# A 384-byte constant table moved behind three large tiles in SBUF

**Profiler page.** The page is one execution under the profiler, slowest core; times in us unless marked ns, Lnnn a source line. Parts: engine busy times, 40 slices in busy tenths (PEclk is TensorE's granted clock), DMA queues, the critical chain, the costliest instruction groups (busy, mean ns, idle before and its releaser), DMA issues.

```text
span 1585.0 us, 22469 instructions
## 1 busy us (share of the span) xinstructions
PE 1504.4 (95%) x8952; PEld 1197.7 (76%) x8952; DVE 1161.3 (73%) x1425; ACT 787.4 (50%) x927; POOL 64.0 (4%) x49
## 2 busy tenths in 40 slices
PE   4999999989999999998999999799999999999993
PEld 2667877768888888886688768578888888888883
DVE  4779866666666665546678765579999999999994
ACT  3534246242222222224542464577777777777774
POOL 8200000000000000000000000110000000000002
PEclk8999998989999999999999999999999999999996
DMA  9453211435656664531211005299999999999975
GB/s 350 145 199 108 81 41 54 161 132 187 186 185 186 186 196 145 188 109 53 66 47 52 27 28 180 95 366 410 411 397 400 399 399 389 390 398 399 398 274 172
DMA packets 94599, 340.33 MB, mean 215 GB/s; under 512 B 10016, under 2 KB 14240, under 8 KB 91808
## 3 DMA queue, kind: packets, MB, share of 16 engines
q1 hardware_dynamic: 92192, 330.51, 57.2%
q0 software_dynamic: 2304, 8.39, 1.4%
HBM read 316.84 MB, written 22.02 MB: 214 GB/s over the span
## 4 chain that ended last, share of the span: by engine, by line
PE 89%; DVE 4%; DMA 3%; ACT 2%; issue 1%; SPq 0%; POOL 0%; POOLq 0%; ACTq 0%; DVEq 0%
PE ps L648 34%; PE ps L1219 10%; PE ps L1221 10%; PE ps L1220 10%; PE ps L951 2%; PE ps L979 2%; DMA scr<-in_ada 1%; DVE scr L1715 1%; PE ps L963 1%; PE ps L806 1%; PE ps L798 1%; PE ps L661 1%; PE ps L1061 1%; PE ps L1062 1%; PE ps L1063 1%
## 5 line engine op out<-in xcount | busy, mean ns | idle before, releaser
L1712 DVE TENSOR_TENSOR wlm<-rawm,hlo 128x2048 fp32r<-128x2048 f32 x120 | 274.8, 2290 | 21.5 <-ACT hlo L1329 20.2
L1260 ACT ACTIVATE whi<-raw 128x1024 fp32r<-128x1024 f32 (+1 forms) x112 | 123.2, 1103 | 311.0 <-PE ps L648 261.9
L1329 ACT ACTIVATE hlo<-rawm 128x2048 fp32r<-128x2048 f32 x120 | 230.1, 1919 | 70.5 <-PE ps L1221 69.2
L648 PE MATMUL ps<-hhi,whi 128*128 128x512 f32 x624 | 253.6, 406 | 1.9 <-DVE wlo L1722 1.9
L1722 DVE TENSOR_TENSOR wlo<-raw,whi 128x1024 fp32r<-128x1024 f32 (+1 forms) x112 | 144.9, 1294 | 149.1 <-ACT whi L1260 146.8
L648 PE MATMUL ps<-hlo,whi 128*128 128x512 f32 x624 | 245.1, 393 | 0.0
L648 PE MATMUL ps<-hhi,wlo 128*128 128x512 f32 x624 | 245.0, 393 | 0.0
L1220 PE MATMUL ps<-wlm,xgh 128*128 128x512 f32 x480 | 186.8, 389 | 0.0
L1712 DVE TENSOR_TENSOR wlm<-rawm,whm 128x2048 fp32r<-128x2048 f32 x60 | 137.5, 2291 | 27.5 <-ACT whm L1329 27.5
L648 PEld LDWEIGHTS ps<-hhi,whi 128*128 128x128 f32 x624 | 118.2, 189 | 38.8 <-issue 12.3
L1219 PE MATMUL ps<-hlo,xgh 128*128 128x512 f32 x360 | 141.6, 393 | 0.6 <-issue 0.6
(11 more groups left out here) (323 smaller groups left out, 2514.9 us busy)
## 6 DMA issues: line engine op xcount, KB each, us to landing
rawm<-in_wm SPq DMA_DIRECT2D x360, 512.0 KB, 8.0
raw<-in_w SPq DMA_DIRECT2D x96, 512.0 KB, 3.6
adah<-in_ada SPq DMA_DIRECT2D x56, 512.0 KB, 4.4
scr<-in_ada SPq DMA_DIRECT2D x20, 1024.0 KB, 6.5
raw<-in_w SPq DMA_DIRECT2D x16, 704.0 KB, 4.3
xs<-scr SPq DMA_DIRECT2D x15, 512.0 KB, 5.3
ys<-yb SPq DMA_DIRECT2D x15, 512.0 KB, 8.9
xg<-xs SPq DMA_DIRECT2D x14, 512.0 KB, 7.2
```

The lines of the kernel that those rows point to most:

```text
L648: ins = pe.matmul(ps[:, b, :], a, r[:, k0 + k, :], start=(start and first and k == ks[0] and n == 0), stop=(stop and last and k == ks[-1] ...
L1260: act.activation(whi[:, slot, 0:width], raw[:, slot, 0:width], ACT.Copy).then_inc(sem("hi_ready"), 1)
L1329: act.activation(hi_pair(q), raw_pair(q), ACT.Copy).then_inc(sem("him_ready"), 1)
L1712: return dve.tensor_tensor(out, a, b, op)
```

**Old kernel.**

| | before |
|---|---|
| median of 3 runs | 1586.28 us (1585.83 to 1587.15) |
| profiled execution, its own time | 1587.15 us |
| span in the profile | 1585.0 us |
| TensorE matmul busy | 1504.4 us (95%) |
| VectorE busy | 1161.3 us (73%) |
| ScalarE busy | 787.4 us (50%) |
| mean granted TensorE clock | 0.97 |
| share of TensorE in the chain that ended last | 89% |

**Reference program.**

```python
def modulate(x, g, shift, scale):
    return rmsnorm(x, g) * (1.0 + scale[:, None, :]) + shift[:, None, :]

for l in range(DEPTH):
    mod = jnp.einsum('bd,kde->kbe', c_act, ada_w[l]) + ada_b[l][:, None, :]
    sh1, sc1, gt1 = jnp.split(mod[0], 3, axis=-1)
    sh2, sc2, gt2 = jnp.split(mod[1], 3, axis=-1)
    h = modulate(x, norm_mix_g[l], sh1, sc1)
    y = token_mixer(h, cos, sin, w_in[l], ...)
    x = x + gt1[:, None, :] * y
    h = modulate(x, norm_ffn_g[l], sh2, sc2)
    f = swiglu(h, ...) if l % 2 == 0 else moe_ffn(h, ...)
    x = x + gt2[:, None, :] * f
return rmsnorm(x, final_norm_g)
```

**Patch.** The declaration of mod is moved from ahead of x to behind hlo. The tiles are packed in the order of declaration, so x, hhi (with sq2 over it) and hlo each start 384 bytes a partition earlier, and mod itself starts 49,152 bytes later. What is declared before mod (cst, par, cact) and behind hlo (sclg, small, and all others) stays where it was. No instruction, wait, transfer or shape is changed.

```diff
@@ -195,7 +195,6 @@
         cst = sb("cst", [N_CONST])
         par = sb("par", [N_PAR])
         cact = sb("cact", [DC])
-        mod = sb("mod", [96])
         x = sb("x", [DC, S])
         with ExitStack() as room:
             hhi = sb("hhi", [DC, S], F32R, stack=room)
@@ -203,6 +202,7 @@
             sq2 = sb("sq2", [DC, S], stack=room)
             ctx.enter_context(room.pop_all())
         hlo = sb("hlo", [DC, S], F32R)
+        mod = sb("mod", [96])
         sclg = sb("sclg", [4, DC])
         small = sb("small", [224])
         cosb = sb("cosb", [S])
```

**Effect.** New time over old: 1.0085, so slower.

| | before | after |
|---|---|---|
| median of 6 runs each | 1586.00 us (1580.29 to 1587.15) | 1598.72 us (1589.73 to 1600.58) |
| ratio, 95% interval | | 1.0085 (1.0064 to 1.0104) |
| span in the profile | 1585.0 us | 1591.2 us |
| TensorE matmul busy | 1504.4 us | 1514.1 us |
| at the lower clock level (1.2 GHz), whole trace | 97 us | 90 us |

The kernel is slower by 0.85%, clear of the noise. Instructions and their order on every engine are the same. Executions of one kernel differ with their mean granted clock, so equal clocks are compared here: at 0.971 five executions of the kernel before took 1586.01 to 1586.50 us, and seven of the changed kernel 1597.86 to 1600.58 us. The two profiled spans are only 6.2 us apart.

A forecast was written before the change was run, and what follows sets the result against it. The prediction took TensorE to bound nearly the whole span. With nothing removed and nothing added, it summed to 0.0 us on 1586.3 us and forecast 1586.3 us, range 1584.6 to 1588.4.

The forecast's parts named there:

- TensorE bounds the kernel where the change acts: Dense feed-forward stretch and expert stage: TensorE busy 357.3 of 360 us and 514.3 of 516 us, bounding nearly the whole span.
- nothing is removed or added: Whole kernel: the change removes and adds no instruction, wait or byte, so 0.0 us on 1586.3 us.
- The sum: Whole kernel: nothing removed, nothing added, leaving only whether a duration hangs on a start address; 0.0 us expected.
- The step that failed: Convolution taps: slices start 4 bytes further on each, 510 and 509 elements take 750 and 746 ns, no jump between offsets.
- equal subtractions from hlo and from whm: Expert stage: the same subtraction takes 2290 ns from hlo and 2291 ns from whm, tens of kilobytes apart.
- 0.07: Whole kernel: the chance the prediction gave to a slower time.
- The rival named in the prediction: Matmuls reading hhi or hlo: a changed start costs each of 3,312 some 3 to 4 ns, about 1598 us; slower 0.07.

**Why the prediction was wrong.**

The prediction was 1586.3 us with a range up to 1588.4, and 0.90 on no change. The kernel took 1598.72 us, 0.85% more.

The main cause: moving mod put hhi and hlo, the tiles that TensorE streams, 128 bytes modulo 256 away from the tiles that its weights are loaded from. The 512-column matmuls in such a sequence then follow each other further apart: 232.3 instead of 227.7 ns from start to start in the gate and up projections, at a granted clock of 1.00 in both, and 229.5 instead of 227.4 ns in the expert stage. Over the 4,153 steps compared in the four stages that are slower this adds up to 13.2 us on a TensorE that is nearly always busy. It is shown from both sides. With everything from x on moved by the same 384 bytes, hhi and hlo starting where they do after the change, the kernel took 1585.40 us with a step of 227.7 ns. With hhi and hlo in their old place and only what stands behind them moved by 128 bytes, it took 1596.37 us with 232.3 ns. The kernel before took 1583.28 us beside these two.

Point by point:

- That TensorE bounds the kernel where the change acts was right. It stayed busy for 190.0 of 190 us in a stretch of gate and up projections and got through 790 instead of 804 matmuls of 512 columns.
- That nothing is removed or added was right as to instructions and bytes, and useless as to time. The sum set the change in duration to 0.0 us, and this was the term that was wrong: it measured 3.6 to 4.6 ns on each step between matmuls that stream hhi or hlo in the mixers and the gate and up projections, and 2.1 ns on average in the expert stage, 13.2 us together.
- The step that failed is the one that carried this zero: VectorE's convolution taps, whose output slices start 4 bytes further on each time and take 750 and 746 ns, were read as if they spoke for TensorE. They spoke for VectorE, and for VectorE it was true: its subtraction from the moved tile kept its 2290 ns. For TensorE what counted was how its streamed tile lies to its weight tile, and no row of another engine has such a pair in it.
- The other piece of evidence, equal subtractions from hlo and from whm, was rightly discounted in the prediction itself: tiles a multiple of 512 bytes apart say nothing of finer offsets. The streamed and weight tiles of all the products that slowed down stood at the same offset modulo 256 in the kernel before, so its trace had no sample of them at unequal offsets. The right reading of that was "not sampled", worth a much larger chance than 0.07.
- The rival named in the prediction, 3 to 4 ns on each of the 3,312 matmuls that read hhi or hlo and about 1598 us, came out nearly to the microsecond, by luck. It read the 3 to 4 ns from groups of the kernel before, in which all these offsets agreed, so they had another origin, and it blamed a start that is not where it was. The start alone is harmless: with the three tiles moved by 2048 bytes the kernel took 1584.91 us, by 256 bytes 1585.28 us. In the expert stage matmuls whose operands had not moved were slowed too. The first of the three products on the unmoved tile whm took a median of 394 instead of 389 ns.

That last point has a trace of its own (instructions by tile; duration is shortest/median/longest in ns), before:

```profile
L1219 PE MATMUL ps<-whm,xgh x120: 389/389/389, 1034.5 to 1530.1; 128*128 128x512 f32 x120
```

and after:

```profile
L1219 PE MATMUL ps<-whm,xgh x120: 389/394/397, 1038.7 to 1536.9; 128*128 128x512 f32 x120
```

whm comes right after a stretch on hlo. By the starts in the trace, the mean steps in a row of twelve on whm and wlm are 228 to 236 ns for the first eight matmuls and back at 226.7 ns for the next three; before the change the first eleven stood at 226.7 ns. So the slowness outlasts the stretch with unequal offsets by some eight matmuls and dies out once the offsets agree. That ScalarE's writes into hlo at the same time play a part in this stage was not excluded.

Who collides with whom was narrowed, not seen. In the gate and up projections TensorE's long matmuls read only hhi, hlo, whi and wlo. Steps during which neither VectorE nor ScalarE was at work were 232.4 ns after the change (157 steps) against 226.7 ns before (160). In layer 1's mixer, such steps with no DMA packet under way either were 233.5 ns (37 steps) against 227.5 ns (38). So the loss doesn't need another engine or DMA. The Trainium skill, page "SBUF — State Buffer", section "Who interferes with whom", gives TensorE two read ports, one for the moving operand and one for the weight load, and calls them independent. The runs here speak against it: the steps are 232.3 against 227.7 ns between kernels with the same instructions, and they follow how these two operands lie to each other, which two reads without any bearing on each other would not give. The measurement decides.

The granted clock is no cause: it was 1.00 in the stretches compared. It does hide part of the loss in a single profile, since the profiled execution after the change spent 90 us at the lower level and the one before 97 us.

Left open: the mechanism between the two reads, differences other than multiples of 128 bytes, and what of the 0.2% by which the kernel with everything moved stood above the kernel before is more than the lower granted clock of its slowest executions.

**What to carry to other kernels.**

Where TensorE streams fp32r tiles in 512 columns without gaps, place the streamed tiles and the weight tiles at the same offset modulo 256 bytes of a partition, and keep it in mind when a small tile is added, dropped or moved ahead of them: here 384 bytes cost 13 us in 1586, and 256 or 2048 bytes cost nothing that could be told apart. Look for it in the distance between matmul starts at the full clock, in a stretch where TensorE is never idle. A trace in which every tile sits at the same offset says nothing about another offset, and a row of one engine says nothing about the reads of another.

**What the runs showed of the hardware that was not expected.**

- The start-to-start distance of back-to-back 512-column fp32r matmuls depends on where the streamed tile lies relative to the weight tile: in the gate and up projections 227.7 ns when both start at the same offset modulo 256 bytes, in five kernels, and 232.3 ns when they are 128 bytes apart modulo 256, in three kernels that reach this by different moves.
- A sequence whose offsets agree runs at a steady 226.7 ns where nothing disturbs it; after a stretch with unequal offsets it took some eight matmuls to get back there. After the change no step in the gate and up projections was under 228 ns, and single steps ranged up to 241 ns.
- VectorE did not care: the subtraction into wlm from the moved hlo took 2290 ns before and 2289 ns after.
